# A conv and gMLP encoder step on one core: other orders in the first units, an operand sum in halves, high parts first in the last projections

### What is the reference?

```
x = x + RMSNorm(conv_mixer(RMSNorm(x)))       # mixer A
x = x + RMSNorm(sgu_mixer(RMSNorm(x)))        # mixer B

conv_mixer: a, g, z = split(h @ w_in)         # 3 x 1024 columns
            y = causal_dwconv(a * sigmoid(g)) # 31 taps for each channel
            out = (silu(LayerNorm(y)) * silu(z)) @ w_out
sgu_mixer:  u, v = split(gelu(h @ w_uv)); z = h @ w_z   # 2048 columns each
            v = LayerNorm(v)
            s = u * (W_s[group] v + b)        # 128 x 128 for each group and chunk of 128 frames
            out = (s * silu(z)) @ w_out
```

### What does the change do?

It reorders the lists of the engines at seven places and cuts two operations in halves; no arithmetic result is dropped, and no transfer added.

1. Start: row block 2 of x goes ahead of the weights of unit 1 in the lists of SP, ACT and DVE.
2. SP issues the loads of x tiles 12 and 13 behind the weights of unit 4, of 14 to 16 behind those of unit 5.
3. ACT: the Silu of line 1625 and the next one go ahead of the squares of tiles 10 to 13; these come one by one between the copies of rows 4 to 7.
4. POOL: `c_store` is issued in unit 3j + 2 in place of 3j + 1.
5. S4 of the first half in two halves of 1024 columns for each step.
6. `o_mean` of a later tile ahead of `o_post_norm` on DVE.
7. `b_first_tiles`: after weight row 0 of the first tile, rows 1 to 3 take the two products with the high weights, then rows 1 and 2 their low ones, then the second tile's rows 0 to 2, and the first tile's low row 3. In the second half the second operand tile is split ahead of weight row 3.
8. The last tile's gain, `b_gain`, in two halves, each released by its own half of the matmuls.

```diff
@@ operand parts and their order
+        S4r0 = at(r2_at + KD * WIDTH[0] * 4, "S4r0", [P, KD, WIDTH[0]])
-               "S4": [(all_k, at(r2_at + KD * WIDTH[0] * 4, "S4r0", [P, KD, WIDTH[0]])[:, 0:KH, TH[0]:])]},
+               "S4": [(ks, S4r0[:, ks, TH[0]:]) for ks in (slice(0, KH // 2), slice(KH // 2, KH))]},
-                 + [(f"S4{c}", 0) for c in "abc"] for h in range(2)]
-        SPLIT = [[("S2", 0), ("S1", 0), ("S3", 0), ("S4", 0)],
+                 + [(f"S4{c}", i) for c in "abc" for i in range(len(SR[h]["S4"]))] for h in range(2)]
+        SPLIT = [[("S2", 0), ("S1", 0), ("S3", 0), ("S4", 0), ("S4", 1)],
@@ SP
             x_row(1, 0)
+            x_row(2, 0)
             a_load(1)
-            x_row(2, 0)
...
-            for t in range(8, NTILES):
+            for t in range(8, 12):
                 x_load(t)
             for n in range(2 * UNITS_A):
                 if 3 < n + 3 < 2 * UNITS_A:
                     a_load(n + 3)
+                if n == 1:
+                    for t in (12, 13):
+                        x_load(t)
                 if n == 2:
+                    for t in range(14, NTILES):
+                        x_load(t)
                     c_load(0)
@@ POOL
                 if BY_VECTOR <= n + 2 < 2 * UNITS_A:
                     a_low_added(n + 2)
-                if m == 1:
+                if m == 2:
                     c_store(JA * h + j)
-                if m == 2:
                     z_store(JA * h + j)
@@ ACT
-                act.wait_ge(q_s, s_added(h, step, len(SR[h][n]) - 1))
-                for ks, raw in s_parts(h, n)[parts or slice(None)]:
+                for i, (ks, raw) in list(enumerate(s_parts(h, n)))[parts or slice(None)]:
+                    act.wait_ge(q_s, s_added(h, step, min(i, len(SR[h][n]) - 1)))
...
                 for i in range(h, 4):
+                    if (h, i) == (1, 3):
+                        t_high(TILES[h][1], 0)
                     b_high(h, i)
-                if h == 1:
-                    t_high(TILES[h][1], 0)
...
-            for k in range(3, 6):
-                n1_high(k, 0)
-                n1_square(2 * k + 2)
-                n1_square(2 * k + 3)
+            n1_high(3, 0)
+            n1_square(8)
+            n1_square(9)
             act.wait_ge(a_norm, 3)
             nc.scalar.activation(zc[:, 0:CW], zc[:, 0:CW], ACT.Silu).then_inc(a_zs, 1)
             a_gate(2, 1)
-            for k in range(6, KD):
+            for k in range(4, KD):
                 n1_high(k, 0)
+                n1_square(k + 6)
@@ DVE
                     o_gain(first + i - 1)
-                    o_post_norm(first + i - 1)
                 if 0 <= i + 2 < n:
                     o_mean(first + i + 2)
+                if 0 <= i - 1 < n:
+                    o_post_norm(first + i - 1)
...
+                if t == NTILES - 1:
+                    for c in range(2):
+                        cols = slice(512 * c, 512 * (c + 1))
+                        dve.wait_ge(o_sq, bi(t) + 1 + c)
+                        nc.vector.tensor_tensor(t7[0:n, cols], PS[0:n, b_pair(t) + c, :], gpb[0:n, cols], ALU.mult)\
+                            .then_inc(o_pm, 1)
+                    return
@@ PE
+            def b_rows_high(h, t, rows_in):
+                n, s = rows(t), s7_slot(t)
+                for i in rows_in:
+                    k = K_ORDER[h][i]
+                    pe.wait_ge(b_hi, KB * h + i + 1)
+                    for c in range(2):
+                        out, wh = PS[0:n, b_pair(t) + c, :], Wbh[k // 8][:, k % 8, 512 * c:512 * (c + 1)]
+                        nc.tensor.matmul(out, s7h[s][:, k, 0:n], wh, start=False, stop=False)
+                        nc.tensor.matmul(out, s7l[s][:, k, 0:n], wh, start=False, stop=False)
...
-                order = [(t, i) for t in (first, first + 1) for i in range(4)]
+                order = [(first, 0), (first, "rows")] + [(first + 1, i) for i in range(3)] + [(first, "row 3")]
+                order += [(first + 1, 3)]
                 order += [(t, i) for i in range(4, KB) for t in (first, first + 1)]
                 for t, i in order:
+                    if i == "rows":
+                        b_rows_high(h, t, range(1, 4))
+                        b_rows_low(h, t, range(1, 3))
+                        continue
+                    if i == "row 3":
+                        b_rows_low(h, t, (3,))
+                        continue
```

More of the change, by code:

```diff
@@ L1598, in _ @@
             first_high(1)
+            first_high(2)
             a_high(1)
-            first_high(2)
             first_high(3)
@@ L2205, in q_stage @@
                 for i in range(1 if h == 1 else 2, 4):
+                    if (h, i) == (1, 3):
+                        t_low(first + 1, 0)
                     b_low(h, i)
-                if h == 1:
-                    t_low(first + 1, 0)
                 q_gate_u(h, 0, KB - 1)
@@ L2233, in b_gain @@
                     dve.wait_ge(o_post, bi(t))
-                dve.wait_ge(o_sq, bi(t) + (2 if t == NTILES - 1 else 1))
+                if t == NTILES - 1:
[5 more added lines that the diff above has]
+                    return
+                dve.wait_ge(o_sq, bi(t) + 1)
                 nc.vector.tensor_tensor(t7[0:n, :], banks(b_pair(t))[0:n, :], gpb[0:n, :], ALU.mult).then_inc(o_pm, 1)
@@ L2239, in b_post_norm @@
                 dve.wait_ge(o_r2, bi(t) + 1)
-                dve.wait_ge(o_pm, bi(t) + 1)
+                dve.wait_ge(o_pm, bi(t) + (2 if t == NTILES - 1 else 1))
                 dve.wait_ge(n1_ld[s], 16 * (x_loads(s) + t // 2 + 1))
@@ L2269, in _ @@
             first_low(1)
+            first_low(2)
             a_low(1)
-            first_low(2)
             first_low(3)
@@ L2640, in b_row, with b_rows_low @@
                              Wbl[k // 8][:, k % 8, 512 * c:512 * (c + 1)], i == 0, i == KB - 1)
+            def b_rows_high(h, t, rows_in):
[7 more added lines that the diff above has]
+                        nc.tensor.matmul(out, s7l[s][:, k, 0:n], wh, start=False, stop=False)
+            def b_rows_low(h, t, rows_in):
+                n, s = rows(t), s7_slot(t)
+                for i in rows_in:
+                    k = K_ORDER[h][i]
+                    pe.wait_ge(b_lo, KB * h + i + 1)
+                    for c in range(2):
+                        nc.tensor.matmul(PS[0:n, b_pair(t) + c, :], s7h[s][:, k, 0:n],
+                                         Wbl[k // 8][:, k % 8, 512 * c:512 * (c + 1)], start=False, stop=False)
             def b_first_tiles(h):
                 first, last_sub = TILES[h][0], SUBS[h] - 1
-                order = [(t, i) for t in (first, first + 1) for i in range(4)]
+                order = [(first, 0), (first, "rows")] + [(first + 1, i) for i in range(3)] + [(first, "row 3")]
+                order += [(first + 1, 3)]
                 order += [(t, i) for i in range(4, KB) for t in (first, first + 1)]
                 for t, i in order:
+                    if i == "rows":
[5 more added lines that the diff above has]
+                        continue
                     if t == first:
```

### What does the profiler show before the change?

How to read it: one execution, slowest core, us unless ns; L and a number is a source line. 1 busy time by engine, 2 the same in 40 slices (tenths; PEclk the granted TensorE clock), 3 DMA queues, 4 the chain that set the end, 5 groups by cost and what they waited for, 6 DMA issues and landing times.

```text
span 2230.9 us, 29955 instructions
## 1 busy us (share of the span) xinstructions
PE 2208.4 (99%) x11815; PEld 1941.6 (87%) x11815; DVE 1594.9 (71%) x1983; ACT 969.1 (43%) x1453; POOL 360.8 (16%) x517
## 2 busy tenths in 40 slices
PE   8999999999999999999999999999999999999998
PEld 7788899999888887888888888888889999998887
DVE  5789999997788988999986327852296666667321
ACT  6443334333453225665665114642235656656110
POOL 1111111111221112111210101211012122120000
PEclk9999999999999999999999999999999999999999
DMA  9465666655444313333246435452213333236321
GB/s 313 164 162 135 159 171 175 170 151 149 170 156 172 116 68 109 95 119 121 94 137 223 128 123 207 147 179 85 86 59 93 107 97 103 89 102 242 139 95 37
DMA packets 135292, 303.75 MB, mean 136 GB/s; under 512 B 18160, under 2 KB 54768, under 8 KB 133616
## 3 DMA queue, kind: packets, MB, share of 16 engines
q1 hardware_dynamic: 106192, 203.27, 27.3%
q0 software_dynamic: 28960, 98.57, 15.5%
HBM read 223.40 MB, written 78.75 MB: 135 GB/s over the span
## 4 chain that ended last, share of the span: by engine, by line
PE 69%; DMA 1%; DVE 1%; ACT 0%; issue 0%; POOL 0%; SPq 0%; DVEq 0%; ACTq 0%
PE PS L2327 21%; PE PS L2329 21%; PE PS L2328 21%; PE PS L2578 2%; PE PS L2334 1%; PE PS L2333 1%; PE PS L2442 1%; DMA s_scratch<-m 0%; DMA rawb<-wb_out_in 0%; PE PS L2420 0%; DMA st<-s_scratch 0%; DVE s7l L1653 0%; ACT s7h L1547 0%; PE PS L2566 0%; PE PS L2429 0%
## 5 line engine op out<-in xcount | busy, mean ns | idle before, releaser
L1715 DVE SCALAR_TENSOR_TENSOR acc<-cp,cw,acc 128x513 f32<-128x513 f32 (+3 forms) x464 | 367.0, 791 | 14.3
L2327 PE MATMUL PS<-HAh,Wh 128*128 128x512 f32 (+2 forms) x960 | 340.9, 355 | 10.6 <-DVE HAl L1658 4.3
L2328 PE MATMUL PS<-HAl,Wh 128*128 128x512 f32 (+2 forms) x960 | 338.8, 353 | 0.0
L2329 PE MATMUL PS<-HAh,Wl 128*128 128x512 f32 (+2 forms) x960 | 338.7, 353 | 0.0
L2327 PEld LDWEIGHTS PS<-HAh,Wh 128*128 128x128 f32 x960 | 180.3, 188 | 28.7 <-DVE HAl L1658 3.3
L2327 PE MATMUL PS<-Wbh,s7h 128*128 128x512 f32 x512 | 200.3, 391 | 1.9 <-DVE Wbl L1653 1.1
L2327 PE MATMUL PS<-Vh,HBh 128*128 128x512 f32 x512 | 199.6, 390 | 0.0
L2329 PE MATMUL PS<-Wbh,s7l 128*128 128x512 f32 x512 | 199.3, 389 | 0.0
L2328 PE MATMUL PS<-Wbl,s7h 128*128 128x512 f32 x512 | 199.3, 389 | 0.0
L2329 PE MATMUL PS<-Vh,HBl 128*128 128x512 f32 x512 | 199.2, 389 | 0.0
L2328 PE MATMUL PS<-Vl,HBh 128*128 128x512 f32 x512 | 199.2, 389 | 0.0
(11 more groups left out here) (247 smaller groups left out, 5213.6 us busy)
## 6 DMA issues: line engine op xcount, KB each, us to landing
raw<-wa_in_in SPq DMA_DIRECT2D x48, 512.0 KB, 3.9
Wl<-wa_in_in POOLq DMA_DIRECT2D x39, 512.0 KB, 5.6
rawv<-wb_v_in SPq DMA_DIRECT2D x64, 256.0 KB, 5.0
QWr<-wb_uz_in SPq DMA_DIRECT2D x64, 256.0 KB, 2.7
v_scratch<-vb POOLq DMA_DIRECT2D x64, 256.0 KB, 2.6
vt<-v_scratch SPq DMA_DIRECT2D x32, 512.0 KB, 3.9
s_scratch<-m POOLq DMA_DIRECT2D x32, 512.0 KB, 4.0
rawb<-wb_out_in SPq DMA_DIRECT2D x28, 512.0 KB, 8.0
```

What stands on the lines that cost most here:

```text
L1715: return nc.vector.scalar_tensor_tensor(out=out, in0=src, scalar=w, in1=first, op0=ALU.mult, op1=ALU.add)
L2327: nc.tensor.matmul(out, wh, xh, start=start, stop=False, skip_group_check=seeded)
L2328: nc.tensor.matmul(out, wh, xl, start=False, stop=False, skip_group_check=seeded)
L2329: return nc.tensor.matmul(out, wl, xh, start=False, stop=stop, skip_group_check=seeded)
```

### How fast was the old version?

| | |
|---|---|
| median of 3 runs | 2234.0 us (2232.95 to 2235.39) |
| the profiled execution | 2232.69 us, its span 2230.9 us |
| granted TensorE clock | 0.999 of 2.4 GHz |
| DVE busy | 1594.9 us (71%), 1983 instructions |
| ACT busy | 969.1 us (43%), 1453 |
| POOL busy | 360.8 us (16%), 517 |
| DMA | 303.75 MB, mean 136 GB/s |

### Faster or slower?

The edit saved 0.69% of the run time.

Faster by 0.69%: the median of the changed kernel is 2218.97 us (2218.7 to 2220.96, 6 runs) against 2234.99 (2232.95 to 2237.94, 6 runs), a ratio of 0.9931 (95% interval 0.9921 to 0.9942). The forecast was 2222.4 with a range of 2218.5 to 2229.5; direction and range held, but 16.0 us were gained where 11.6 were worked out.

What follows compares the result with a forecast made beforehand. TensorE (PE), busy 99%, was taken as the bound, so only its holes count. Nine terms summed to 11.6 us, taking the profiled 2232.69 to 2221.1, or 2222.4 on the median; range 2218.5 to 2229.5.

Steps and rivals of the forecast that it cites:

- The sum by holes: Whole kernel: each edit is worth the PE stalls it removes, each priced at idle + 0.16; 11.6 us in all.
- (e): DVE, first half: the mean's product ahead of the post-norm removes two of PE's three waits for rm; 0.75 us.
- (g): Last projection's first tiles, first half: high products ahead of low rows remove PE's wait for Wbl; 1.0 us.
- (i): Last tile's gain by halves: DVE's final sum starts sooner, until POOL's reciprocal binds; 0.35 us.
- (a): Start: row 2 of x ahead of the second weight block moves three matmuls into the hole; 0.7 us.
- (b): SP: later loads of x rows 12 to 16 let unit 4's weights land sooner, removing PE's wait for Wl; 1.64 us.
- (c): ACT: Silu of z's first chunk ahead of four squares and two copies removes PE's wait for zc; 2.96 us.
- (d): POOL: each store of c behind one more Wl removes PE's two stalls for Wl, units 16 and 22; 2.2 us.
- (f): Sum S4 by halves: ACT copies one while DVE sums the other, removing PE's stall of 1.5 idle; 1.7 us.
- (h): Last projection's first tiles, second half: stalls worth 1.5 go, a new one of about 1.2 comes; net 0.3 us.
- The first rival: First stage: full DVE takes back part of PE's gain from (a) to (d), up to 5.2 us; chance 0.20.
- The slower rival: POOL: later stores of c delay ACT's Sigmoid, stalling PE at every third unit; 6.6 us slower, 2240.6; chance 0.04.

Runs made afterwards that it cites:

- the low-first version: Changed kernel, with PE taking the low products of weight rows 1 and 2 ahead of row 3's high ones in the last projection's second half: 2218.49 us.

### Why was the prediction right, and where it was off?

- The sum by holes held. At full clock in both profiles 13.3 us were gained for 11.6 forecast, and no term but one is off by more than 0.3. (e), (g) and (i) were not undone singly; they rest on the starts in the table. The weight loads' share of 87% (Perfetto Trace Analysis in the Trainium skill, Identifying the Most-Contended Engine) rose to 88% and told nothing of what there was to gain; a gain or loss at 28 us was found unchanged at the last matmul, so later matmuls make nothing good; only a later wait can.
- What was mis-sized is the price of a stall, "idle + 0.16". It is a lower bound. At the full clock already it lacks 0.1: the working had the starts one pitch apart right behind the stall, but the second one comes 0.33 after the 52.27 of the earlier trace rows, not 0.23:

```profile
52.60 0.39 PE L2328 MATMUL PS<-HAl,Wh 128*128 128x512 f32 x1
```

  Over the stalls that went this is 0.9 of the 1.7 by which 13.3 exceeds 11.6. And behind some stalls the granted clock stood at half for 7 to 13 matmuls, 0.2 us each. The profile that I had showed full clock everywhere, and it was one of the faster executions. Adding 1.3 to take the forecast over to the median assumed that the changed kernel's median lies as far above its profile as that of before; it does not (2218.97 and 2219.36).
- (a): right on idle time (0.69 for 0.7). With the clock it is 2.1, outside its bounds of 0.3 to 1.3. The signs named for it did not come: HAl was to stay near 3.6 and is at 1.8 and 0.9 in the two profiles, and of Wl nothing above 0.3 was to be left, where 1.5 and 1.6 stand ahead of unit 1. It is the same hole under another name; it ends where it did (12.29 before, 12.31 and 12.25).
- (b), (c): the sum is right (4.89 for 4.6), and the two stalls lost 1.64 and 2.97 by the starts, as priced. But the edits are not independent, as the working took them to be: undone singly they cost 2.4 and 1.2.
- (d): 2.33 by the table, 1.8 when undone. (e), (f), (g), (i): within 0.2. In (f) no more than 0.2 to spare had been worked out, and PE went through.
- (h): 1.15 for 0.3. The new wait came as named, for Wbh on ACT, but with 0.6 to 0.7 idle in place of 1.1, 0.8 lost; and the three stalls of before cost 1.5 as counted and 0.3 more by their slower restarts.
- The first rival took next to nothing, but DVE did not move as far as PE. Its statistics at the end of the stage came 4.1 sooner in the first profile (519.92 in place of 524.06), PE's transposes 6.4, so that the 2.3 of slack was just used up there (a hole of 0.2 ahead of them at 519.98). It is the later store of c that used it up, as the timelines of DVE and PE show, first with the store undone, then in the changed kernel:

```profile
516.62 0.69 DVE L1802 BATCH_NORM_STATS2 bst<-PS 128x6 f32<-128x512 f32 x1
519.64 0.60 PE L2434 MATMUL PS<-con,yb 128*128 128x128 f32 x4
...
519.23 0.69 DVE L1801 BATCH_NORM_STATS2 bst<-PS 128x6 f32<-128x512 f32 x1
519.98 0.66 PE L2433 MATMUL PS<-con,yb 128*128 128x128 f32 x4
```

  In all four profiles with the store in its old place the statistics end 2.3 ahead of the transposes, in all ten with a later place PE starts these within 0.1 of their end. With the start faster as well, DVE moved along again: the version with unit 1's high products first kept its gain.
- The slower rival is a true mechanism with the wrong point. The store behind one more Wl costs DVE's slack and some 0.2 of PE; behind the store of z it costs 16.5.

### What carries over to other kernels?

Where one engine is busy 99%, list its holes with their releasers and price each edit by them; two holes behind the same queue are one term. Take several profiles before pricing, since one execution may miss what a stall costs in most others: here the first profile had the full clock, and by their mean clock 45 of 55 timed runs had not. Where a stall waits for the second of two operand parts, do the products with the first part ahead: it closed three stalls here without a single operation more.

### What was not expected of the hardware?

Behind a stall of PE of 1.5 to 4.5 us idle the granted clock went to its lower level (1.2 GHz) in some executions and not in others of the same program: at the start, low in two of three profiles with the old order (stalls of 1.8 to 2.2) and, right behind unit 1's stall, in one of nine with the new one (1.1 to 1.6). Behind PE's wait for Wl of unit 4 it was low after 2.1 and 2.4 us idle and stayed full after 1.5 (two profiles). Behind the longest stalls, 4.2 and 4.5, it was low both times; behind others of up to 2.8 (for zc, in two profiles) it stayed full. The Trainium skill (TensorE: Matmul & The Clock Gate, Part 1) has a gate of this kind that follows PE's activity, and says that its phase differs from run to run; the counts above agree. In a tenth profile with the new order (the loads undone) it was low at 8 to 12 us instead (0.57) and cost nothing: PE then had no wait ahead of unit 1, and was at 26.60 where the low-first version was at 26.55. These are all the low stretches that the fourteen profiles have between 7 us and PE's last matmul. The second one of the kernel before was paid back too, by the shorter wait for zc. A low clock costs only where PE is not to wait anyway.
